# A decoder layer on eight cores: x loads first, later sine tables, norms in another order, cold matmuls with k outermost, banks and loads reordered

## The chip, the cores and the metric

The kernel runs on all eight cores of one Trainium2 chip. Each core computes two of the sixteen sequences on its own; nothing is exchanged. The metric is device microseconds of the slowest core, and its median over several runs is compared.

## The reference

One layer of a hybrid decoder, for x of 16 x 2048 x 1024 (float32):

```python
x = x + 0.5 * swiglu(rmsnorm(x, ffn1_norm), ffn1_w_gate, ffn1_w_up, ffn1_w_down)   # width 2816
h = rmsnorm(x, mix_norm)
proj = h @ w_in        # q_lat 384, kv_lat 256, k_rope 32, xc, gB, gC 1024 each, gate_logits 2048
# A: latent attention, 8 heads, QK norm, rotary part (sine and cosine of positions), causal
# B: gB * conv3(gC * xc), causal, depthwise
merged = sigmoid(gA) * (attn @ w_proj_attn) + sigmoid(gB_) * (y_B @ w_proj_conv)
x = x + merged @ w_out
x = x + 0.5 * swiglu(rmsnorm(x, ffn2_norm), ffn2_w_gate, ffn2_w_up, ffn2_w_down)
```

where swiglu(h) = (silu(h @ w_gate) * (h @ w_up)) @ w_down.

## The kernel before, in words

A core has 4096 tokens, in eight groups g of 512. x lies transposed in `xres` (128 partitions x 8 chunks x 512 tokens, float32, two buffers, g % 2). Weights are the left operand of every large matmul (128x128, bf16), the tokens of the group its moving side (512 columns). The stages are written out in `stage_order`: f1(0), f1(1), mx(0), f2(0), mx(1), f1(2), f2(1), mx(2), f1(3), f2(2), ... mx(7), f2(7): f1 and f2 are the two FFNs, mx the mixer of a group.

*The FFN* (`ffn`, L608 on). For each of 22 chunks c of the hidden width: 8 gate matmuls over k (L615) into one bank, 8 up matmuls into another, a Silu on ScalarE (L620), a product on VectorE into `actT` (L622), then the side work that `sched[c]` holds. Banks come in turn from FB = (0, 1, 2, 3). Then 8 chunks of the down projection, 22 matmuls each (L631), added to x on VectorE (L634); f1 takes the squares for the next norm there, f2 stores each finished chunk of x (`tail_store`) and then loads the same chunk of group g+2 into the same place. Both DMAs stand on SP's queue, and the load waits for the store.

*The norm.* `norm_stat` squares a chunk of x on ScalarE (L558, L562) and adds it up on VectorE (L564). `norm_finish` sums over the partitions with a matmul of ones: in float32 (`direct`, L571), or from three bf16 parts made by `norm_split` (four operations of VectorE, L584 to L588) with L575. Then Ln (L577) and Exp (L579) on ScalarE give the factor `rbc`, and `norm_apply` (L592) writes the eight chunks of `hT`. Nearly every norm is side work of the stage before it (`plain_norm`, `latent_sched`). Three are not covered: at the start, and from mx to f2 where no f1 lies between, in groups 0 and 7. There `norm_all` emits all squares and adds, then `norm_finish`, then the applies, behind the whole mixer.

*The mixer* (`mixer`). 24 convolution units of 8 matmuls (L846; banks CB_ = (5, 6, 7) in turn) between the attention's scores (L885, banks 0 to 2) and sums (L917, banks 3 and 4); then the merge (m4, L949 to L970) and the output projection (L984, eight chunks, banks 1 to 7 and 0 in this order), evicted by L988. The last work before a mixer are the transposes of queries and keys (L782, L785), from banks AB = (4, 5, 6, 7) in turn; VectorE writes them to QT and KT (L787, L790). QT, KT and other tensors have a counter of their own for what is pending (`Dep`), and the framework derives all waits from these.

*Weights.* Each piece is one DMA that POOL issues (L519), float32 in memory and bf16 in `ring`, which holds 14336 columns: seven gate-up pieces of 2048, or four to five of the others. `w_get` releases the piece used before and `w_fill` issues what then fits, in the order of use. The query, key and value weights, `uqkv` (4352 columns), are one DMA on the same queue.

*The start* (L1017 on). SP issues the parameters, then x of group 0, then x of group 1 (L1011); POOL issues seven pieces, a memset of `Vc` and uqkv. After the first norm VectorE and ScalarE make the sine and cosine tables (L1036 to L1054) in a part of `actT`, before the first product of the first FFN.

## Time and profile before

| | us |
|---|---|
| median of three runs | 3250.1 |
| lowest, highest | 3246.96, 3667.65 |
| the profiled execution | 3248.07 |
| its span, slowest core (core 1) | 3246.4 |
| spans of the other seven | 3229.6 to 3236.9 |

The profiled execution is 1.7 us longer than its span. Engines are called PE (TensorE; PEld its weight loads), DVE (VectorE), ACT (ScalarE), POOL and SP. The clock is the granted one of TensorE: 1.00 is 2.4 GHz, 0.50 is 1.2 GHz. The GB/s count what DMA wrote, so a weight piece counts as bf16. In a timeline a row is the start, the length, the engine and line, the operation, what it writes and reads, how often, and in brackets the idle time before it with what ended that.

### The profile page before, as it was taken

What the parts mean: (1) busy time and instruction counts of PE and PEld (TensorE: products, weight loads), DVE (VectorE), ACT (ScalarE), POOL (GpSimd) and SP (SyncE); (2) the same over time, 40 slices, a digit from 0 to 9 for tenths busy, and PEclk for the clock granted to TensorE, in tenths of its full rate; (3) what the DMA queues carried; (4) which work ended last, traced back from release to release, by engine and by line L of the source; (5) the groups of instructions that cost most, each with busy time, mean ns of one, the idle gap of its engine ahead of it and who ended that gap; (6) DMA issues with size and microseconds to landing.
All of it is one profiled execution on the core that took longest, in us unless ns stands there. A gap on an engine that the chain in (4) does not pass through costs nothing.

```text
span 3246.4 us, 49561 instructions; the slowest of 8 cores (3229.6 to 3246.4 us)
## 1 busy us (share of the span) xinstructions
PE 3103.7 (96%) x16837; PEld 1466.5 (45%) x16837; DVE 1358.6 (42%) x2697; ACT 1164.9 (36%) x1912; POOL 390.6 (12%) x726
## 2 busy tenths in 40 slices
PE   3999989999999999999999989999999999999989
PEld 1444434444444444454444434444444444444434
DVE  3335544553344533434335642445434344343331
ACT  2233333432326323373233321435224452235520
POOL 1110111011100111001110011101111011110010
PEclk9999989999999999999999999999999999999989
DMA  7997787899885989848898998888987869976577
GB/s 134 138 149 123 129 130 120 163 154 153 144 141 110 159 141 157 141 86 143 145 153 137 166 147 148 135 158 148 156 147 125 161 114 150 149 130 120 95 127 142
DMA packets 122788, 451.85 MB, mean 139 GB/s; under 512 B 13744, under 2 KB 14768, under 8 KB 122416
## 3 DMA queue, kind: packets, MB, share of 16 engines
q0 software_dynamic: 103824, 414.82, 79.3%
q1 hardware_dynamic: 18720, 33.85, 3.3%
q8 instruction: 143, 2.34, 0.3%
q14 instruction: 101, 0.83, 0.1%
HBM read 846.62 MB, written 16.78 MB: 266 GB/s over the span
## 4 chain that ended last, share of the span: by engine, by line
PE 90%; DMA 3%; ACT 3%; DVE 2%; issue 2%; SPq 0%; ACTq 0%; DVEq 0%
PE bank L615 38%; PE bank L631 19%; PE bank L846 9%; PE bank L984 3%; PE bank L949 3%; PE bank L965 3%; PE bank L956 3%; PE bank L885 3%; ACT actT L889 2%; PE bank L655 2%; DMA xres<-x 2%; DMA out<-xres 2%; PE bank L970 1%; PE bank L917 1%; PE bank L717 1%
## 5 line engine op out<-in xcount | busy, mean ns | idle before, releaser
L615 PE MATMUL bank<-hT,ring 128*128 128x512 bf16 x5632 | 1244.0, 381 | 22.5 <-DVE hT L592 10.2
L615 PEld LDWEIGHTS bank<-hT,ring 128*128 128x128 bf16 x5632 | 551.1, 98 | 701.7 <-issue 50.4
L519 POOL DMA_DIRECT2D ring<-ws x720 | 382.9, 534 | 2829.3 <-PE bank L615 1154.3
L631 PE MATMUL bank<-actT,ring 128*128 128x512 bf16 x2816 | 611.7, 379 | 0.0
L622 DVE TENSOR_TENSOR actT<-sg,bank 128x512 bf16<-128x512 f32 x352 | 240.4, 687 | 768.7 <-PE bank L615 537.6
L620 ACT ACTIVATE sg<-bank 128x512 f32<-128x512 f32 x352 | 208.7, 598 | 610.6 <-PE bank L615 585.4
L631 PEld LDWEIGHTS bank<-actT,ring 128*128 128x128 bf16 x2816 | 275.6, 98 | 332.2
L889 ACT ACTIVATE actT<-bank,negM 128x512 bf16<-128x512 f32 (+3 forms) x640 | 352.1, 631 | 135.2 <-PE bank L917 95.3
L846 PE MATMUL bank<-hT,ring 128*128 128x512 bf16 x1536 | 364.0, 380 | 6.1 <-DVE KT L790 2.9
L885 PE MATMUL bank<-QT,KT 96*128 96x512 bf16 (+3 forms) x640 | 206.5, 349 | 36.2 <-ACT actT L889 27.9
L634 DVE SCALAR_TENSOR_TENSOR xres<-bank,xres 128x512 f32<-128x512 f32 x128 | 88.4, 691 | 330.1 <-PE bank L631 330.0
L846 PEld LDWEIGHTS bank<-hT,ring 128*128 128x128 bf16 x1536 | 145.6, 98 | 157.7 <-issue 10.7
L562 ACT ACTIVATE sq<-xres 128x512 f32<-128x512 f32 x168 | 101.5, 627 | 285.0 <-DVE xres L634 224.4
L917 PEld LDWEIGHTS bank<-Vc,actT 128*128 128x128 bf16 x2176 | 132.4, 98 | 87.0 <-issue 6.7
L917 PE MATMUL bank<-Vc,actT 128*128 128x65 bf16 x2176 | 164.3, 193 | 1.7 <-DVE actT L892 1.3
L564 DVE TENSOR_TENSOR acc<-acc,sq 128x512 f32<-128x512 f32 x168 | 116.0, 690 | 114.9 <-ACT sq L562 105.8
L592 DVE SCALAR_TENSOR_TENSOR hT<-xres,par_sb,rbc 128x512 bf16<-128x512 f32 x192 | 133.1, 746 | 14.1 <-ACT rbc L579 14.1
L892 DVE TENSOR_TENSOR actT<-actT,trib 128x128 bf16<-128x128 bf16 x256 | 55.6, 222 | 178.3 <-ACT actT L889 177.4
L973 DVE TENSOR_TENSOR actT<-bank,actT 128x512 f32<-128x512 f32 x64 | 44.3, 692 | 193.5 <-PE bank L965 92.6
L949 PE MATMUL bank<-hT,ring 128*128 128x512 bf16 x512 | 121.6, 381 | 0.4 <-DMA ring<-ws 0.3
L965 PE MATMUL bank<-convT,ring 128*128 128x512 bf16 x512 | 121.0, 379 | 0.0
L956 PE MATMUL bank<-hT,ring 128*128 128x512 bf16 x512 | 121.0, 379 | 0.0
(118 smaller groups left out, 2135.5 us busy)
## 6 DMA issues: line engine op xcount, KB each, us to landing
ring<-ws POOLq DMA_DIRECT2D x352, 512.0 KB, 7.9
ring<-ws POOLq DMA_DIRECT2D x128, 704.0 KB, 9.3
ring<-ws POOLq DMA_DIRECT2D x64, 896.0 KB, 11.8
ring<-ws POOLq DMA_DIRECT2D x64, 768.0 KB, 9.9
ring<-ws POOLq DMA_DIRECT2D x104, 256.0 KB, 9.3
xres<-x SPq DMA_DIRECT2D x64, 256.0 KB, 9.8
out<-xres SPq DMA_DIRECT2D x64, 256.0 KB, 9.2
uqkv<-ws POOLq DMA_DIRECT2D x1, 1088.0 KB, 32.4
```

The costliest lines, as they stand in the source:

```text
L519: [lambda e, off=off, wo_=wo_, F=F: e.dma_start(out=ring[:, off:off + F], in_=ws_d[:, wo_:wo_ + F])],
L615: op("pe", lambda e, k=k, a_=a_, wv=wv, pb=pb: e.matmul(pb[:], lhsT=wv[:, a_, k, :], rhs=hT[:, k, :], start=(k == 0), stop=(k == 7)), read ...
L620: op("act", lambda e, b=b, bg=bg: e.activation(out=sg[b][:], in_=bg[:], func=AF.Silu), reads=[dbg], writes=[d_sg[b]])
L622: op("dve", lambda e, b=b, bu=bu, c=c: e.tensor_tensor(out=actT[:, c, :], in0=sg[b][:], in1=bu[:], op=ALU.mult), reads=[d_sg[b], dbu], wri ...
L631: op("pe", lambda e, kc=kc, wv=wv, ab=ab: e.matmul(ab[:], lhsT=wv[:, kc, :], rhs=actT[:, kc, :], start=(kc == 0), stop=(kc == NFC - 1)), r ...
L846: op("pe", lambda e, k=k: e.matmul(pb_[:], lhsT=wv[:, k, wi, :], rhs=hT[:, k, :], start=(k == 0), stop=(k == 7)), reads=[dw, d_hT[k]], wri ...
L885: op("pe", lambda e: e.matmul(ps[:, 0:n], lhsT=KT[0:96, h, kt * 128:(kt + 1) * 128], rhs=QT[0:96, h, c0:512], start=True, stop=True), read ...
L889: op("act", lambda e: e.activation(out=pt[pb][:, 0:n], in_=ps[:, 0:n], func=AF.Exp, scale=sc, bias=negM[:]), reads=[dps, d_negM], writes=[ ...
L917: op("pe", lambda e, j=j, jmin=jmin, pb=pb, kt=kt, h=h, Ov=Ov, last=last: e.matmul(Ov[:, j, :], lhsT=pt[pb][:, (j - jmin) * 128:(j - jmin ...
L949: op("pe", lambda e, k=k, wv=wv, pga=pga: e.matmul(pga[:], lhsT=wv[:, 12 + k, :], rhs=hT[:, k, :], start=(k == 0), stop=(k == 7)), reads=[ ...
L956: op("pe", lambda e, k=k, wv=wv, pgb=pgb: e.matmul(pgb[:], lhsT=wv[:, 20 + k, :], rhs=hT[:, k, :], start=(k == 0), stop=(k == 7)), reads=[ ...
L965: op("pe", lambda e, k=k, wv=wv, pyb=pyb: e.matmul(pyb[:], lhsT=wv[:, k, :], rhs=convT[:, k, :], start=(k == 0), stop=(k == 7)), reads=[dw ...
```

## The change

1. *Start.* SP issues x of group 0 ahead of the parameters. Before its weight pieces POOL waits for chunk 5 of x. TensorE runs 30 matmuls on a zeroed chunk into bank 7 that nothing reads. x of group 1 is loaded within the first FFN, one chunk after each of chunks 1 to 8; its norm is ten chunks later in the side work. Angles and tables are made after chunks 2, 3, 5, 6 and 8, in the place of QT, and uqkv is issued after chunk 12.
2. *Uncovered norms.* In mx(0) and mx(7), squares and adds follow the eviction of each chunk of x. The square of chunk 7 isn't added: a second float32 matmul takes it. An Ln of one column stands ahead of the norm's matmul, so that the table is loaded there.
3. *Behind them* (`cold`) the first two chunks of the FFN are done together: for each k four matmuls, into four banks, then the two evictions with their side work.
4. *Banks.* The FFN after a mixer starts with bank 1; a mixer's convolutions start with a bank that the last two transposes don't use.
5. *x loads.* The eight loads of group g+2 are issued after the eighth store.

```diff
+    def wait(self, engname, reads):
+        eng = self.E[engname]
+        self._emit_waits(eng, self._collect(eng, self._flat(reads), ()))
...
-    tA, d_tA = units[0]
-    tB, d_tB = units[1]
-    tC, d_tC = units[2]
-    tI, d_tI = units[3]
+    QT_f = QT[:].rearrange("p a b -> p (a b)")
+    tA, tB, tC, tI = [QT_f[:, i * 1024:(i + 1) * 1024].bitcast(F32) for i in range(4)]
+    d_tA, d_tB, d_tC, d_tI = [[Dep(f"tt{i}")] + d_QT for i in range(4)]
...
-    def norm_stat(xb, c, ai=0):
+    def norm_stat(xb, c, ai=0, direct=False):
...
+        if direct and c == 7:
+            return
...
+    def ln_table():
+        op("act", lambda e: e.activation(out=n_ra[:, 0:1], in_=epsT[:], func=AF.Ln), reads=[d_epsT], writes=[d_nra])
...
-            op("pe", lambda e: e.matmul(pb[:], lhsT=onesD[:], rhs=acc[:], start=True, stop=True),
-               reads=[d_ones, d_acc], writes=[dpb])
+            op("pe", lambda e: e.matmul(pb[:], lhsT=onesD[:], rhs=acc[:], start=True, stop=False),
+               reads=[d_ones, d_acc], writes=[dpb], signal=False)
+            op("pe", lambda e: e.matmul(pb[:], lhsT=onesD[:], rhs=sqb[1][:], start=False, stop=True),
+               reads=[d_ones, d_sq[1]], writes=[dpb])
...
+        ln_table()
         if stats:
             for c in range(8):
-                norm_stat(xb, c)
+                norm_stat(xb, c, 0, True)
...
+        def gu_mm(parts, ks):
+            for k in ks:
+                for (a_, wv, dw, pb, dpb) in parts:
...
+        def gu_ev(c, bg, dbg, bu, dbu):
             b = c % 2
-            (bg, dbg), (bu, dbu) = bks
-            op("act", lambda e, b=b, bg=bg: e.activation(out=sg[b][:], in_=bg[:], func=AF.Silu),
-               reads=[dbg], writes=[d_sg[b]])
-            op("dve", lambda e, b=b, bu=bu, c=c: e.tensor_tensor(out=actT[:, c, :], in0=sg[b][:], in1=bu[:], op=ALU.mult),
+            op("act", lambda e: e.activation(out=sg[b][:], in_=bg[:], func=AF.Silu), reads=[dbg], writes=[d_sg[b]])
+            op("dve", lambda e: e.tensor_tensor(out=actT[:, c, :], in0=sg[b][:], in1=bu[:], op=ALU.mult),
...
+        def parts_of(c, keep=()):
+            wt, dw = w_get(f"{f}gu{c}", keep=keep)
+            wv = wt.rearrange("p (a k m) -> p a k m", a=2, k=8)
+            return [(a_, wv, dw) + psum(FB) for a_ in range(2)]
+
+        c0 = 0
+        if cold:
+            ps = [parts_of(0), parts_of(1, keep=(f"{f}gu0",))]
+            gu_mm(ps[0] + ps[1], range(8))
+            for c in range(2):
+                gu_ev(c, *(ps[c][0][3:] + ps[c][1][3:]))
+            c0 = 2
+        for c in range(c0, NFC):
+            p = parts_of(c)
+            gu_mm(p[0:1], range(8))
+            gu_mm(p[1:2], range(8))
+            gu_ev(c, *(p[0][3:] + p[1][3:]))
...
+        i_ = pools.get(AB, 0)
+        free = [AB[(i_ + n) % 4] for n in range(2)]
+        pools[CB_] = [n for n in range(3) if CB_[n] in free][0]
...
+        pools[FB] = 1
...
+    for c in range(8):
+        load_x(0, c)
...
-    for c in range(8):
-        load_x(0, c)
+    op("dve", lambda e: e.memset(hTb[1][:, 0, :], 0.0), writes=[d_hTb[1][0]])
...
+    for i in range(30):
+        op("pe", lambda e: e.matmul(banks[7][:], lhsT=hTb[1][:, 0, 0:128], rhs=hTb[1][:, 0, :], start=True, stop=True),
+           reads=[d_hTb[1][0]], writes=[d_bank[7]])
+    fw.wait("pool", [d_x[0][5]])
...
     norm_all(0, 0, P_G1, True)
-    if ng > 1:
-        for c in range(8):
-            load_x(1, c)
...
+    def angles():
+        op("dve", lambda e: e.tensor_tensor(out=tA[:], in0=posf[:, :, None].broadcast_to([128, NTILE, 16]),
...
+    def reduce_angle(shift):
...
+    def sine(dst, d_dst):
+        op("act", lambda e: e.activation(out=dst[:], in_=tB[:], func=AF.Sin), reads=d_tB, writes=[d_dst])
+
+    def load_uqkv():
+        fw.dma("pool", s_uq, [lambda e: e.dma_start(out=uqkv[:], in_=ws_d[:, offs["uqkv"]:offs["uqkv"] + UQKV])],
+               writes=[d_uqkv])
...
-            sm_ = {}
             if nk == "f1":
                 sm_ = plain_norm(ng_ % 2, nhb, P_G1, True)
+            else:
+                sm_ = {8 + c: [L(norm_stat, xb, c, 0, True)] for c in range(8)}
             mixer(xb, hb, g, sm_)
             if nk == "f2":
-                norm_all(xb, nhb, P_G2, True)
+                norm_all(xb, nhb, P_G2, False)
...
+        cold = i == 0 or (kind == "f2" and stages[i - 1] == ("mx", g))
+        if i == 0:
+            if ng > 1:
+                nsched = {10 + n: t for n, t in sched.items()}
+                for c in range(8):
+                    def lx(c=c):
+                        fw.wait("sp", [d_act[1 + c]])
+                        load_x(1, c)
+                    nsched[1 + c] = nsched.get(1 + c, []) + [lx]
+                sched = nsched
+            for n, t in ((2, angles), (3, L(reduce_angle, 0.0)), (5, L(sine, sinT, d_sin)),
+                         (6, L(reduce_angle, 0.5 * math.pi)), (8, L(sine, cosT, d_cos)), (12, load_uqkv)):
+                sched[n] = sched.get(n, []) + [t]
         if kind == "f1":
-            ffn(xb, hb, "f1", sched, stats_after=True)
+            ffn(xb, hb, "f1", sched, stats_after=True, cold=cold)
         else:
             def tail(c, g=g):
                 store_x(g, c)
-                if g + 2 < ng:
-                    load_x(g + 2, c)
-            ffn(xb, hb, "f2", sched, tail_store=tail)
+                if c == 7 and g + 2 < ng:
+                    for c_ in range(8):
+                        load_x(g + 2, c_)
+            ffn(xb, hb, "f2", sched, tail_store=tail, cold=cold)
```

## Rows read from the trace of the kernel before

**Rows 1.** the page's busy times of each engine and their share

```profile
PE 3103.7 (96%) x16837; PEld 1466.5 (45%) x16837; DVE 1358.6 (42%) x2697; ACT 1164.9 (36%) x1912; POOL 390.6 (12%) x726
```

**Rows 2.** spans and granted clocks of cores 1 and 6

```profile
core 1: 3246.4 us, clock 0.992
core 6: 3236.9 us, clock 0.993
```

**Rows 3.** TensorE's waits, core 1: total us, times, longest

```profile
PE bank L571 <- DVE acc L564: 61.1, 3, 47.6
...
PE bank L575 <- DVE sq L587: 9.0, 1, 9.0
PE bank L615 <- DVE xres L988: 5.7, 6, 0.9
...
PE bank L846 <- DVE KT L790: 2.9, 1, 2.9
PE bank L846 <- DVE QT L787: 2.8, 4, 0.7
```

**Rows 4.** fifth mixer, cores 0 and 1: five engines' busy, clock, DMA share, GB/s

```profile
1780.00:1920.00 140.00, 136.83 (x724) 64.78 (x737) 80.19 (x170) 50.23 (x87) 17.95 (x34) 1.00 0.96 167
...
1780.00:1920.00 140.00, 128.32 (x687) 59.88 (x685) 74.38 (x163) 44.27 (x77) 15.71 (x30) 0.98 0.92 158
```

**Rows 5.** the timeline of the start: us, length, instruction, idle before it

```profile
1.56 3.84 POOL L519 DMA_DIRECT2D ring<-ws  x7 [0.86 <-POOLq L321]
...
46.07 0.63 ACT L562 ACTIVATE sq<-xres 128x512 f32<-128x512 f32 x1 [1.45 <-DMA xres<-x]
...
47.64 2.04 PE L571 MATMUL bank<-acc,onesD 128*128 128x512 f32 x2 [47.64 <-DVE acc L564]
...
52.28 11.47 PE L615 MATMUL bank<-hT,ring 128*128 128x512 bf16 x32 [2.59 <-DVE hT L592]
```

**Rows 6.** the chain of work that ended last, at the first down projection

```profile
140.81 37.99 PE bank L631 x176
```

**Rows 7.** DMA queues (packets, MB, share): 44 to 48, twice 20 to 40, 80 to 120 us

```profile
q1 hardware_dynamic: 601, 1.09, 88.5%
...
q0 software_dynamic: 598, 2.67, 81.2%
...
q1 hardware_dynamic: 608, 1.11, 22.8%
...
q0 software_dynamic: 1609, 5.85, 100.5%
```

**Rows 8.** the timeline at the first uncovered norm (mixer 0 to second FFN)

```profile
425.53 1.89 DVE L988 TENSOR_TENSOR xres<-bank,xres 128x512 f32<-128x512 f32 x3 [3.26 <-PE bank L984]
...
441.23 2.05 PE L571 MATMUL bank<-acc,onesD 128*128 128x512 f32 x2 [6.74 <-DVE acc L564]
...
443.35 1.28 ACT L577 ACT_TABLE_LOAD   x1 [3.22 <-PE bank L571]
...
446.16 5.39 DVE L592 SCALAR_TENSOR_TENSOR hT<-xres,par_sb,rbc 128x512 bf16<-128x512 f32 x8 [5.08 <-ACT rbc L579]
...
447.06 12.05 PE L615 MATMUL bank<-hT,ring 128*128 128x512 bf16 x32 [3.79 <-DVE hT L592]
...
452.36 1.28 ACT L620 ACT_TABLE_LOAD   x1 [6.30 <-PE bank L615]
...
456.37 0.42 DVE L584 CAST sq<-acc 128x512 bf16<-128x512 f32 x1
...
458.95 0.81 PE L575 MATMUL bank<-sq,onesB 128*128 128x512 bf16 x3
```

**Rows 9.** the timeline at the last uncovered norm

```profile
3124.95 15.24 PE L615 MATMUL bank<-hT,ring 128*128 128x512 bf16 x51 [3.79 <-DVE hT L592]
```

**Rows 10.** window of 2 us in the first uncovered norm, columns as rows 4

```profile
438.00:440.00 2.00, 0.00 (x0) 0.00 (x0) 1.66 (x3) 1.53 (x3) 0.00 (x0) 0.61 0.97 144
```

**Rows 11.** SyncE's timeline in the fifth mixer: last load of x

```profile
1868.71 0.33 SPq L1011 DMA_DIRECT2D xres<-x  x1
```

More of the change, by code:

```diff
@@ L605, in norm_all, with ffn @@
             norm_apply(xb, hb, gcol, c)
-    def ffn(xb, hb, f, sched, stats_after=False, tail_store=None):
+    def ffn(xb, hb, f, sched, stats_after=False, tail_store=None, cold=False):
         hT, d_hT = hTb[hb], d_hTb[hb]
-        for c in range(NFC):
-            wt, dw = w_get(f"{f}gu{c}")
-            wv = wt.rearrange("p (a k m) -> p a k m", a=2, k=8)
-            bks = [psum(FB), psum(FB)]
-            for a_, (pb, dpb) in enumerate(bks):
-                for k in range(8):
+        def gu_mm(parts, ks):
+            for k in ks:
+                for (a_, wv, dw, pb, dpb) in parts:
                     op("pe", lambda e, k=k, a_=a_, wv=wv, pb=pb: e.matmul(pb[:], lhsT=wv[:, a_, k, :], rhs=hT[:, k, :],
@@ L1041, in build_program @@
     C2 = TWO_PI - C1
-    for (shift, dst, d_dst) in ((0.0, sinT, d_sin), (0.5 * math.pi, cosT, d_cos)):
-        op("dve", lambda e, shift=shift: e.tensor_scalar(out=tB[:], in0=tA[:], scalar1=shift, scalar2=None, op0=ALU.add),
-           reads=[d_tA], writes=[d_tB])
+    def angles():
+        op("dve", lambda e: e.tensor_tensor(out=tA[:], in0=posf[:, :, None].broadcast_to([128, NTILE, 16]),
+                                             in1=par[:, None, P_INVF:P_INVF + 16].broadcast_to([128, NTILE, 16]), op=ALU.mult),
+           reads=[d_posf, d_par], writes=d_tA)
+    def reduce_angle(shift):
+        op("dve", lambda e: e.tensor_scalar(out=tB[:], in0=tA[:], scalar1=shift, scalar2=None, op0=ALU.add),
+           reads=d_tA, writes=d_tB)
         op("dve", lambda e: e.tensor_scalar(out=tI[:], in0=tB[:], scalar1=1.0 / TWO_PI, scalar2=None, op0=ALU.mult),
-           reads=[d_tB], writes=[d_tI])
-        op("dve", lambda e: e.tensor_copy(out=tC[:], in_=tI[:]), reads=[d_tI], writes=[d_tC])
+           reads=d_tB, writes=d_tI)
+        op("dve", lambda e: e.tensor_copy(out=tC[:], in_=tI[:]), reads=d_tI, writes=d_tC)
         op("dve", lambda e: e.scalar_tensor_tensor(out=tB[:], in0=tC[:], scalar=-C1, in1=tB[:], op0=ALU.mult, op1=ALU.add),
-           reads=[d_tC, d_tB], writes=[d_tB])
+           reads=[d_tC, d_tB], writes=d_tB)
         op("dve", lambda e: e.scalar_tensor_tensor(out=tB[:], in0=tC[:], scalar=-C2, in1=tB[:], op0=ALU.mult, op1=ALU.add),
-           reads=[d_tC, d_tB], writes=[d_tB])
+           reads=[d_tC, d_tB], writes=d_tB)
         op("dve", lambda e: e.tensor_scalar(out=tB[:], in0=tB[:], scalar1=-3.1415925, scalar2=3.1415925, op0=ALU.max, op1=ALU.min),
-           reads=[d_tB], writes=[d_tB])
-        op("act", lambda e, dst=dst: e.activation(out=dst[:], in_=tB[:], func=AF.Sin), reads=[d_tB], writes=[d_dst])
-    fw.dma("pool", s_uq, [lambda e: e.dma_start(out=uqkv[:], in_=ws_d[:, offs["uqkv"]:offs["uqkv"] + UQKV])], writes=[d_uqkv])
+           reads=d_tB, writes=d_tB)
+    def sine(dst, d_dst):
[3 more added lines that the diff above has]
+               writes=[d_uqkv])
     def merged(*ds):
```

3 lines of the change are left out of this document (removed).

## The prediction

> **What bounds the kernel now.** I read the busy shares first [rows 1]: TensorE is busy 96% of the span and every other engine under half of it. So only two things can give time back, idle time of TensorE and matmuls run at the lower of its two clock levels. The spans of the cores come next [rows 2]: core 1 sets the time with 3246.4 us, 9.5 us above the next one, so what only core 1 suffers counts up to 9.5 us and no more. The program's own time, 3248.07 us, is 1.7 us above the span, and 2 us below the median of 3250.1. Then TensorE's waits on core 1 [rows 3] name the places: 61.1 us in three waits for the sum of squares (47.6 of them at the start, 6.7 at each of two boundaries), 9.0 us once on norm_split, six waits of 0.95 us for an eviction of the output projection, and 2.9 + 4 x 0.7 us where a mixer's first convolution wants a bank. The window of the fifth mixer on two cores [rows 4] shows that the 9.0 us is core 1's alone: TensorE is busy 136.8 of 140 us on core 0, 128.3 on core 1.
>
> **The start.** Before, the seven first weight pieces are issued together with x [rows 5]: the last Square comes at 46.07 us, the norm's matmul at 47.64, the first weight matmul at 52.28. The down projection of the first FFN starts at 140.81 [rows 6]; I cost everything up to there as one term, since the sine stall lies in it too.
>
> Now x and the parameters go alone: 2.10 + 0.27 = 2.37 MB. A stretch that carried x almost alone moved 1.09 MB in 4 us [rows 7], 272 GB/s, so 8.7 us. With about 2.4 us until the first bytes (an estimate: one issue at 1 us and as much again) that is 11.1 us. POOL waits for chunk 5, about 8 us, and issues seven pieces in 3.84 us [rows 5]. Beside 1.11 MB of x the ring queue moved 2.67 MB at 81.2% share of 20 us, 164 GB/s of its share; 5.85 MB at 100.5% of 40 us, 146 GB/s, in this very FFN [rows 7]. I take 160, nearer to the row with a full queue: a piece of 0.524 MB takes 3.28 us, so gu1 lands at 17.7. The norm would let matmuls start at about 15.6: the last Square at 10.2, then the 6.2 us of before less the one add of 0.8 that is dropped. So the weights set the start, and the norm, the warm-up matmuls (30 x 0.43 = 13 us at the most) and the sines (3.6 us bursts on VectorE, beside 3.45 us of matmuls per chunk and two spare banks) are priced at nothing under them. Were the cover gone, the warm-up would cost up to 3 us. The 32 matmuls of the cold pair take about 8.6 us (see the norms), one wait of 1.4 follows, and chunk 2 starts at 27.7. A matmul at the upper level is 37.99/176 = 0.216 us [rows 6], a chunk 16 of them, 3.45. If TensorE set the pace, the down projection would start at 27.7 + 20 x 3.45 = 96.7.
>
> But the lead is gone: before, seven pieces lay in the ring at 52 us and x of the second group and uqkv had landed too. Now they move inside this FFN. uqkv is issued after piece 18, in the same queue: piece 19 lands at 11.1 + 20 x 3.28 + 7.7 (x, 2.10 MB at 272) + 7.0 (uqkv, 1.11 MB at 160) = 91.4, three chunks follow, 101.8. I add 2 us for the lower clock level after a wait of about 5 us and for the first down piece, which lands after it is wanted: 104. And 2 us more in the next FFN, which begins without a lead. Gain 140.8 - 104 - 2 = 35. Bounds: at 168 GB/s (the 2.67 MB over 20 us less the 1.11 MB of x at 272) TensorE nearly sets the pace, 98, gain 43; at 146, 108.5, and pieces that take 3.59 us against 3.45 cost some 4 us more after it, gain 28.
>
> **The two uncovered norms** [rows 8, 9]. Before, all eight evictions come first and then seven adds; the norm's pair starts at 441.23. Now Square and add follow each eviction on VectorE, which waits for ScalarE between the two: 0.60 (spacing of evictions) + 0.09 + 0.10 + 0.63 (Square [rows 5]) + 0.11 + 0.60 = 2.13 us a chunk, slower than the 1.73 us of eight matmuls. From 425.53 the last eviction ends at 439.6, its Square at 440.3; the add of chunk 6 ends at 439.0, so the first pair runs 439.05 to 441.1 and the new second pair to 443.15, against 443.28 before: the moved stats and the doubled matmul cancel (the clock had fallen by then [rows 10], so the pair keeps its 2.05 us). What is left is the table load of 1.28, now beside the matmuls: 1.4 us. Then the order: before, eight matmuls walk behind the applies (5.39 us for eight), and the other 24 take 12.05 - 5.1 = 6.9 us, 1.7 more than at the upper level, so some 8 at the lower one. With k outermost all 32 are dense: 8 x 0.43 + 24 x 0.216 = 8.6 instead of 12. Against that, all four banks fill at once, so chunk 2 waits for a Silu: table load 1.28 [rows 8] + 0.6, less three matmuls, 1.35 us. At the last boundary: chunk 2 came at 3124.95 + 15.24 - 19 x 0.216 = 3136.1 [rows 9], now 3123.55 + 8.6 + 1.35 = 3133.5, gain 2.6. At the first boundary norm_split of the next norm stands on VectorE between the two evictions, and TensorE's L575 behind it: before it started at 456.37, ended about 459.0, and TensorE came at 458.95, in time. Now it starts 2 us after the last cold matmul and lasts 2.6: chunk 2 at 445.65 + 8.6 + 4.9 = 459.15, against 459.6. Gain 0. Together 2.6; bounds -3 (the clock falls again in that wait) and +6 (the norm's pairs at half their time).
>
> **Banks.** pools[FB] = 1 starts the FFN on a bank long free: the six waits of 0.95 go [rows 3], 5.7 us; bounds 4 and 5.7. The down projection then ends on a score bank, but transposes and a convolution (3 us) lie before the first score. The chosen convolution bank takes away 2.9 + 2.8; in the first mixer the scores then wait some 0.5 us for QT: 5.2, bounds 4.5 and 5.7.
>
> **x loads after all stores.** Before, load c waits for store c and blocks store c+1 on SP; the last load is issued at 1868.71 on core 1 [rows 11], and the norm waits for it. Now all eight are issued just behind store 7, about 1789 us, and land by about 1810, 35 us before they are wanted. Slowest core 3246.4 to 3236.9 [rows 2]: 9.5. Bound from the other side: the burst of 2.10 MB delays the ring by 7.7 us; the convolution pieces have a margin of about 4 by my count, so up to 4 us are lost on every core.
>
> The Trainium skill ("DMA: Bandwidth & Descriptors", "Queues, rings and completion order") says that each DMA engine goes round its queues packet by packet, so two full queues alternate whatever they carry. By that the burst would take more from the ring than its bytes say; the trace agrees in part: beside a full ring x got 1.11 MB against 2.67 [rows 7]. Its effect is the third rival.
>
> **Sum.** From core 6: 3236.9 + 1.7 - 35 - 2.6 - 5.7 - 5.2 = 3190.1 us; I forecast 3190.
>
> **The rivals.**
> 1. The ring keeps up (168 GB/s or better). For it: 164 beside x [rows 7]. Against: 146 in the FFN itself. Gain at the start 43: 3182.
> 2. x or the ring start slower. For it: eight cores read at once. x at 160 GB/s, the rate taken for the ring, moves everything by 6: 3196; with a ring at 146 as well 3203.
> 3. The burst of loads starves the ring in the fifth mixer, which had its DMA at 0.92 to 0.96 share [rows 4]: 4 to 8 us on every core, 3196.
> 4. Slower than before: without a lead TensorE waits at every chunk, its clock stays at the lower level, and from chunk 9 of the first FFN through its down projection chunks cost twice: 13 x 3.45 + 8 x 4.75 = 83 us, 3273. It decides from 60 us lost, some 15 chunks. Against it: a chunk at the lower level takes 6.9 us, the ring brings a piece in 3.3, so the waits would vanish and the clock rise. The warm-up can only help it.
> 5. The cold order and moved stats bring nothing or lose (bound -3): 3195.
>
> **Chances.** Forecast 0.47 (its own range 3184 to 3197), rival 1 0.20, rival 2 0.15, rival 3 0.10, rival 4 0.01, rival 5 0.07. The range over the likely ones, with the unknown ring rate, is 3176 to 3206. 2% (about what a measurement of this kernel can tell) is 65 us, that is 3185.1: rival 1 nearly whole and a fifth of the forecast lie below it, so 0.28 faster, 0.71 within, 0.01 slower.
>
> **What would show it.** Right: the first cold matmul near 15 to 18 us; a wait of 3 to 7 us of TensorE on a ring DMA near chunk 19 of the first FFN; its down projection at 102 to 106; the pair of norms ending within 0.3 us of before, followed by no table load; a wait for norm_split of some 4 us at the first boundary; no wait of L615 on L988; no wait on L587 in the fifth mixer; spans of the cores within 5 us. Wrong: the down projection at 97 (rival 1) or above 110 (rival 2), ring waits at 1795 to 1815 us (rival 3), granted clock at the lower level in 60 to 140 us (rival 4).

## The result and the profile after

The changed kernel took 3204.0 us in its profiled execution and 3206.04 us in a second one, 0.9866 of the time of before (95% interval 0.9824 to 0.9908): about 44 us less, where 60 were forecast. The time lies inside the stated range of 3176 to 3206, at its far end. That is a gain, but less than the 2% that count as faster. Executions in which one die ran at a lower clock are left out here and below; of the experiment e11, where all were such, the other die's four cores are read.

The page of the changed kernel: the spans in its first line, then busy time by engine, with its share of the span.

```profile
span 3202.2 us, 49364 instructions; the slowest of 8 cores (3192.8 to 3202.2 us)
...
PE 3095.4 (97%) x16552; PEld 1472.7 (46%) x16873; DVE 1355.4 (42%) x2695; ACT 1164.0 (36%) x1915; POOL 390.6 (12%) x726
```

The spans now lie within 9.4 us of each other; core 1, which stood 9.5 us above the rest [rows 2], has 3197.0. TensorE's waits on the slowest core (total us, times, longest) say which steps came true (the costliest group, 82 short waits in the attention, is the same before and after):

```profile
...
PE bank L579 <- DVE acc L569: 12.6, 3, 4.8
PE bank L624 <- DVE hT L602: 7.6, 3, 2.6
PE bank L624 <- DMA ring<-ws: 6.5, 2, 4.0
PE bank L585 <- DVE sq L597: 4.1, 1, 4.1
PE bank L986 <- DVE convT L897: 3.3, 2, 1.8
PE bank L979 <- DVE convT L897: 3.3, 1, 3.3
PE bank L624 <- ACT sg L630: 2.9, 2, 1.5
PE bank L873 <- DMA ring<-ws: 2.6, 1, 2.6
```

(The numbering has moved: L571 of before is L579 with L581, L575 is L585, L615 is L624, L846 is L873, L949 and L956 of the merge are L979 and L986.) Of [rows 3], the 61.1 us for the sum of squares have shrunk to 12.6, and the 9.0 us of core 1, the six waits for L988 and the five for KT and QT at L846 are gone. New are 6.5 and 2.6 us for weights, 4.1 us for norm_split, 2.9 us for a Silu (two waits of 1.5; the one of 5.0 at the start of before is gone), and 6.6 us in which the merge waits for convT. The last was in no step of the prediction.

To see where the time went I cut every core's trace at four kinds of places: the first matmul of a down projection, of a mixer's scores, of its merge's product with convT (L995, the third group of a merge, behind two of gates), and of its output projection. The table gives the mean over the eight cores in us, so that it adds up; the last two columns belong to the last experiment.

| stretch | before | after | change | all mends | against after |
|---|---|---|---|---|---|
| start to the first down projection | 140.2 | 107.9 | -32.3 | 100.5 | -7.4 |
| from there to mixer 0's first score | 182.0 | 179.3 | -2.7 | 181.7 | +2.4 |
| mixer 0, first score to merge | 53.7 | 57.8 | +4.1 | 53.2 | -4.6 |
| first boundary (output projection 0 to down projection) | 127.3 | 129.5 | +2.2 | 117.4 | -12.1 |
| six like it with a covered norm, together | 549.2 | 542.6 | -6.6 | 542.6 | 0 |
| seven from a down projection to the next score | 1110.3 | 1106.4 | -3.9 | 1107.2 | +0.8 |
| mixers 1, 2, 3, 5, 6, 7, score to merge | 505.5 | 508.6 | +3.1 | 505.6 | -3.0 |
| mixer 4, score to merge | 53.2 | 55.7 | +2.5 | 54.8 | -0.9 |
| mixer 4, merge | 47.1 | 45.6 | -1.5 | 45.6 | 0 |
| last boundary | 106.9 | 103.6 | -3.3 | 98.4 | -5.1 |

The mean span fell by 38.3 us (3235.6 to 3197.2). The slowest core fell by 6 more: it stood 10.8 us above the mean before and stands 5.0 above it after.

How far can such a stretch be trusted? In the runs below much of the program is left as it is in the changed kernel. Where a part is untouched, its mean over the cores differs from run to run: the start by 2.4 us (107.9 here, the highest, and 105.5 to 106.7 in the seven runs that leave it alone), the first boundary by 0.8 (128.7 to 129.5), the last by 1.5 (103.1 to 104.6). The mean span of the changed kernel's second execution is 2.7 us above that of the first. A difference of such a size shows nothing by itself.

**The start**, in the timeline of core 6 (start, length, instruction, and in brackets the idle time before it):

```profile
1.88 9.37 PE L1058 MATMUL bank<-hT 128*128 128x512 bf16 x30 [1.88 <-DVE onesD L1054]
...
11.84 3.84 POOL L522 DMA_DIRECT2D ring<-ws  x7 [11.15 <-DMA xres<-x]
...
14.19 1.98 PE L579 MATMUL bank<-acc,onesD 128*128 128x512 f32 x2 [2.94 <-DVE acc L569]
...
15.96 1.88 PE L581 MATMUL bank<-sq,onesD 128*128 128x512 f32 x2
...
20.43 0.59 PE L624 MATMUL bank<-hT,ring 128*128 128x512 bf16 x2 [2.59 <-DVE hT L602]
23.56 8.77 PE L624 MATMUL bank<-hT,ring 128*128 128x512 bf16 x29 [2.54 <-DMA ring<-ws]
```

POOL issues its first piece at 11.84 us, behind 11.15 us of idle time, and not at 8 (10.7 to 11.8 on the eight cores). The norm was ready at 20.4, and the weights at 23.5. The windows of two us say why chunk 5 came late (busy us of the engines, then clock, DMA share and GB/s):

```profile
2.00:4.00 2.00, 2.00 (x6) 0.64 (x5) 0.03 (x2) 1.32 (x2) 0.00 (x0) 1.00 0.81 100
...
6.00:8.00 2.00, 2.00 (x7) 0.78 (x6) 0.00 (x0) 0.63 (x1) 0.00 (x0) 1.00 0.93 227
...
10.00:12.00 2.00, 1.24 (x6) 0.39 (x4) 1.66 (x3) 1.56 (x3) 0.16 (x1) 1.00 0.99 372
12.00:14.00 2.00, 0.00 (x0) 0.00 (x0) 1.65 (x3) 1.43 (x3) 2.00 (x4) 1.00 0.19 60
```

The 16 engines are 0.8 to 0.9 busy from the start, but move 100 GB/s first and 372 only after 10 us. Behind x comes a hole, 60 GB/s, until the first weight piece moves. Not every core looks like this. Cores 0, 2 and 5 do, but core 3, like 1 and 7, is steady from the first bytes:

```profile
2.00:4.00 2.00, 2.00 (x6) 0.65 (x5) 0.02 (x2) 1.31 (x2) 0.00 (x0) 1.00 0.86 203
...
10.00:12.00 2.00, 0.81 (x4) 0.20 (x2) 1.66 (x3) 1.20 (x3) 0.98 (x2) 1.00 0.85 295
```

The mean from 2 to 12 us is much the same, 227 GB/s on core 6 and 237 on core 3.

**The first boundary**, in the timeline of the same core:

```profile
411.62 2.05 PE L579 MATMUL bank<-acc,onesD 128*128 128x512 f32 x2 [4.81 <-DVE acc L569]
...
417.88 10.01 PE L624 MATMUL bank<-hT,ring 128*128 128x512 bf16 x31 [2.50 <-DVE hT L602]
...
429.99 0.49 DVE L594 CAST sq<-acc 128x512 bf16<-128x512 f32 x1
...
431.95 1.44 PE L585 MATMUL bank<-sq,onesB 128*128 128x512 bf16 x3 [4.07 <-DVE sq L597]
433.19 7.06 PE L624 MATMUL bank<-hT,ring 128*128 128x512 bf16 x22
```

No table load stands between the norm's matmuls and the applies, as forecast: the first cold matmul stands 25.05 us behind the start of the output projection on every core, where it stood 26.55 before. The cold pair takes 7.1 to 10.0 us on the eight cores, 9.2 in the mean. Then L585 waits 4.07 us for norm_split, and the clock falls in that wait (0.50 granted in 432 to 436 us): 22 matmuls take 7.06 us, 0.32 each, where 0.216 is the upper level's.

**The merge of mixer 0** waits for the last convolution:

```profile
340.59 0.69 DVE L897 TENSOR_TENSOR convT<-bank,actT 128x512 bf16<-128x512 f32 x1
341.43 3.10 PE L979 MATMUL bank<-hT,ring 128*128 128x512 bf16 x8 [3.28 <-DVE convT L897]
344.32 2.40 PE L986 MATMUL bank<-hT,ring 128*128 128x512 bf16 x8
```

TensorE stands 3.28 us for an eviction of VectorE, and the next two groups of eight take 3.10 and 2.40 us, where 1.89 is usual (granted clock 0.50 in 342 to 344 us). **Mixer 4** waits for a weight piece:

```profile
1783.54 1.89 PE L873 MATMUL bank<-hT,ring 128*128 128x512 bf16 x8 [2.58 <-DMA ring<-ws]
```

### The profile page after: what moved, and what is told of

It is laid out like the page before. It is cut to its first block, busy times and chain, and to the rows that moved or that the text cites. A ratio compares the mean times of both kernels' runs of the same rounds, so it can differ in the third digit from the quotient of the medians.

```text
span 3202.2 us, 49364 instructions; the slowest of 8 cores (3192.8 to 3202.2 us)
## 1 busy us (share of the span) xinstructions
PE 3095.4 (97%) x16552; PEld 1472.7 (46%) x16873; DVE 1355.4 (42%) x2695; ACT 1164.0 (36%) x1915; POOL 390.6 (12%) x726
## 4 chain that ended last, share of the span: by engine, by line
PE 91%; ACT 3%; DMA 2%; issue 2%; DVE 1%; ACTq 0%; SPq 0%; DVEq 0%; POOL 0%; POOLq 0%
PE bank L624 37%; PE bank L658 19%; PE bank L873 10%; PE bank L986 3%; PE bank L995 3%; PE bank L979 3%; PE bank L912 3%; PE bank L1014 3%; ACT actT L916 2%; PE bank L682 2%; DMA ring<-ws 2%; PE bank L1000 2%; PE bank L947 1%; PE bank L744 1%; PE bank L748 1%
## 5 line engine op out<-in xcount | busy, mean ns | idle before, releaser
L624 PE MATMUL bank<-hT,ring 128*128 128x512 bf16 x5515 | 1234.9, 381 | 23.5 <-DVE hT L602 7.6
L624 PEld LDWEIGHTS bank<-hT,ring 128*128 128x128 bf16 x5632 | 552.6, 98 | 691.8 <-issue 41.2
L658 PE MATMUL bank<-actT,ring 128*128 128x512 bf16 x2760 | 608.7, 379 | 2.9
L658 PEld LDWEIGHTS bank<-actT,ring 128*128 128x128 bf16 x2816 | 275.4, 98 | 332.3
L873 PE MATMUL bank<-hT,ring 128*128 128x512 bf16 x1460 | 346.6, 379 | 7.7 <-DMA ring<-ws 2.6
L873 PEld LDWEIGHTS bank<-hT,ring 128*128 128x128 bf16 x1536 | 145.2, 97 | 152.5 <-issue 4.4
L979 PE MATMUL bank<-hT,ring 128*128 128x512 bf16 x500 | 121.2, 382 | 4.1 <-DVE convT L897 3.3
L986 PE MATMUL bank<-hT,ring 128*128 128x512 bf16 x504 | 121.0, 380 | 3.8 <-DVE convT L897 3.3
## 6 DMA issues: line engine op xcount, KB each, us to landing
xres<-x SPq DMA_DIRECT2D x64, 256.0 KB, 12.6
```

The source lines that it names most:

```text
L624: op("pe", lambda e, k=k, a_=a_, wv=wv, pb=pb: e.matmul(pb[:], lhsT=wv[:, a_, k, :], rhs=hT[:, k, :], start=(k == 0), stop=(k == 7)), read ...
L658: op("pe", lambda e, kc=kc, wv=wv, ab=ab: e.matmul(ab[:], lhsT=wv[:, kc, :], rhs=actT[:, kc, :], start=(kc == 0), stop=(kc == NFC - 1)), r ...
L873: op("pe", lambda e, k=k: e.matmul(pb_[:], lhsT=wv[:, k, wi, :], rhs=hT[:, k, :], start=(k == 0), stop=(k == 7)), reads=[dw, d_hT[k]], wri ...
L979: op("pe", lambda e, k=k, wv=wv, pga=pga: e.matmul(pga[:], lhsT=wv[:, 12 + k, :], rhs=hT[:, k, :], start=(k == 0), stop=(k == 7)), reads=[ ...
L986: op("pe", lambda e, k=k, wv=wv, pgb=pgb: e.matmul(pgb[:], lhsT=wv[:, 20 + k, :], rhs=hT[:, k, :], start=(k == 0), stop=(k == 7)), reads=[ ...
```

## The experiments

All start from the changed kernel unless a diff says more. Stretches are medians over the cores (after: start 107.8, mixer 0 57.7, first boundary 130.3, last 103.5), with the mean of the eight spans (after: 3197.2). Timelines are those of each run's slowest core.

**e4: POOL doesn't wait for x.**

```
-    fw.wait("pool", [d_x[0][5]])
```

> POOL no longer waits for chunk 5 of x before its first seven weight pieces. Theory: x alone lands at about 13 us, and behind it a hole of 2 us passes before the first weights, so that gu1 (23.4) and not the norm (20.4) sets the start. Without the wait the pieces share the queues from 2 us: x 7 lands later, between 20 and 28 us, the norm is then last, and the first dense matmul starts at 26 to 34 us; but seven pieces have landed by then and the FFN keeps a lead of some 2 pieces more, so the wait for piece 19 shrinks. Expected: the first down projection starts between 106 and 112 us (105 to 112 now), so no clear change. Rival: x is starved as before the change (its last chunk at 40 us or later) and the down projection starts after 115 us.

The start took 120.2 us, the execution 3216.5, with a mean span of 3211.6: the rival's side (above 115) came out. The timeline shows the norm late again, with x chunks every 3.3 to 5.3 us:

```profile
14.41 0.63 ACT L565 ACTIVATE sq<-xres 128x512 f32<-128x512 f32 x1 [6.84 <-DMA xres<-x]
18.06 0.63 ACT L565 ACTIVATE sq<-xres 128x512 f32<-128x512 f32 x1 [3.02 <-DMA xres<-x]
...
35.74 2.05 PE L581 MATMUL bank<-sq,onesD 128*128 128x512 f32 x2 [2.09 <-ACT sq L565]
40.38 4.85 PE L624 MATMUL bank<-hT,ring 128*128 128x512 bf16 x11 [2.59 <-DVE hT L602]
```

Its queues from 8 to 30 us (packets, MB, share of the engines' time) show how the two streams divide the engines:

```profile
q0 software_dynamic: 768, 2.80, 76.6%
q1 hardware_dynamic: 768, 1.41, 25.1%
```

Both queues moved the same number of packets, 768. The Trainium skill ("DMA: Bandwidth & Descriptors", "Queues, rings and completion order") says that a DMA engine goes round its queues packet by packet; this trace agrees, to the packet. x packets carry 1.84 KB, those of the weights 3.65, and take a quarter of the time, so x gets 64 GB/s, a chunk in 4.1 us. The wait is thus worth 12 us at the start and 14 in the mean span. The rest of the gain at the start, 20 us (139.9 to 120.2), belongs to the other edits there together: x ahead of the parameters, x of group 1, uqkv and the sines later, the cold order. Which of them brings it wasn't tried.

**e9: POOL waits for chunk 2 instead.**

```
-    fw.wait("pool", [d_x[0][5]])
+    fw.wait("pool", [d_x[0][2]])
```

> POOL waits for chunk 2 of x instead of chunk 5. Theory: with chunk 5 the DMA engines stand nearly idle for 2 us between x and the first weights, and gu1 comes 3 us after the norm; without any wait x is starved (start 13 us later). Chunk 2 lands at about 8.5 us, so the first weights move from about 11 us on, as x ends. Expected: the first cold matmuls dense at 20.5 to 21.5 us instead of 21 to 23.6, the first down projection 1 to 3 us earlier (104 to 106, median of the cores). Rival: three chunks of x in flight beside full weight queues are starved again (x 7 at 17 us or later) and it starts later than 108.

Start 103.2, better than expected (104 to 106), though against the seven runs above the gain is some 3 us and not 4.6; mean span 3193.9.

```profile
9.30 3.84 POOL L522 DMA_DIRECT2D ring<-ws  x7 [8.61 <-DMA xres<-x]
...
20.73 8.32 PE L624 MATMUL bank<-hT,ring 128*128 128x512 bf16 x30 [0.20 <-DMA ring<-ws]
```

TensorE waits 0.20 us for the second piece instead of 2.54, and the norm's pair ends at 17.3 us against 17.8: the hole is closed and x isn't late.

**e6: without the warm-up.** The 30 matmuls that nothing reads are left out; no output depends on them.

```
-    for i in range(30):
-        op("pe", lambda e: e.matmul(banks[7][:], lhsT=hTb[1][:, 0, 0:128], ...), ...)
```

> Leaves out the 30 warm-up matmuls. Theory: the weights set the start (gu1 at 23.4), and the clock has fallen again before the first cold matmul (granted clock 0.50 at 22 to 24 us), so the warm-up buys nothing: the norm's two pairs take 4.1 us instead of 3.7, still ahead of the weights, and the first down projection starts at 105 to 109 us as now. Rival: warmth bought at the start lasts (the pair of cores with the clock up begins its FFN at the upper level); then the first down projection starts 1.5 to 3 us later.

Start 106.7, mean span 3197.9: no effect that shows (with them, the seven runs above have 105.5 to 106.7).

```profile
14.08 2.04 PE L579 MATMUL bank<-acc,onesD 128*128 128x512 f32 x2 [14.08 <-DVE acc L569]
```

The first pair of norm matmuls takes 2.04 us without them and 1.98 with them: in the kernel with them TensorE has stood idle for 2.94 us by then.

**e7: uqkv later**, behind the third chunk of the first down projection.

```
-                         ... (8, L(sine, cosT, d_cos)), (12, load_uqkv)):
+                         ... (8, L(sine, cosT, d_cos)), (NFC + 2, load_uqkv)):
```

> uqkv is issued behind the third down chunk of the first FFN, not behind chunk 12. Theory: uqkv's 1.11 MB in the ring's queue is what TensorE waits for at piece 19 (4 us, plus some 1 us at the lower clock level). Expected: the first down projection starts 3 to 6 us earlier, at 102 to 105 us, no wait for the ring near chunk 19; from there to the first mixer 179.3 us plus 0 to 3, since down pieces and uqkv together are over the rate. Net 2 to 5 us faster. Rival: the ring is simply behind (its pieces take 3.6 us each); then the wait moves into the down projection and the next FFN and the sum of both stretches stays at 287.

Start 101.6, but the next stretch 181.8 instead of 179.3: together 283.4 against 287.1. The mean span, 3193.2, agrees with 4 us. But in the six other runs that leave both stretches alone they took 284.8 to 286.0 together (means; 283.7 here), so only 1 to 2 us are surely the edit's. The wait at chunk 19 is gone, so uqkv was its cause; a wait of 2.2 us for a weight piece in the down projection (L658) has come instead.

**e2: norm_split ahead of the cold pair.** The first side work, norm_split and its matmuls' inputs, is emitted before the 32 matmuls instead of between the evictions.

```
+            if sched.get(0):
+                sched = dict(sched)
+                for t in sched.pop(0):
+                    t()
             ps = [parts_of(0), parts_of(1, keep=(f"{f}gu0",))]
```

> The side work of chunk 0 (norm_split in the second FFN of group 0) is issued ahead of the cold pair. Theory: the first boundary loses since norm_split lies between the evictions of the pair and L585 behind it on TensorE. Expected: the wait of L585 (4.1 us) goes, chunk 2 then waits only 1.5 us for the Silu as at the last boundary, the clock does not fall again, and from the output projection of mixer 0 to the down projection of the second FFN it takes 126 to 127 us instead of 130.5. Rival: the loss is the cold order itself (the pair takes 10 us, not 8.6); then it stays above 129.

First boundary 123.1, 7.2 us less by the medians and 5.9 by the means, more than was expected (126 to 127); mean span 3190.7. The timeline:

```profile
416.22 8.75 PE L624 MATMUL bank<-hT,ring 128*128 128x512 bf16 x32 [2.51 <-DVE hT L602]
...
424.81 0.81 PE L585 MATMUL bank<-sq,onesB 128*128 128x512 bf16 x3
426.44 10.52 PE L624 MATMUL bank<-hT,ring 128*128 128x512 bf16 x48 [0.82 <-ACT sg L630]
```

The wait of 4.07 us is gone, so the clock stays up (48 matmuls in 10.52 us, 0.219 each): 4.1 for the wait less 0.8 that now goes to the Silu, and some 2.4 for L585 and the matmuls behind it at the upper level. That is 5.7 of the 5.9. The cold pair itself takes 8.75 us here and 10.0 in the timeline of after, but that is one core against another: over the cores it is 8.3 to 9.9 us here, 9.0 in the mean, against 9.2.

**e8: the cold order only at the start.** The two boundaries go chunk by chunk as before, with the moved squares, the doubled matmul and the early table.

```
-        cold = i == 0 or (kind == "f2" and stages[i - 1] == ("mx", g))
+        cold = i == 0
```

> The cold pair only in the very first FFN; at both boundaries the FFN starts chunk by chunk as before the change, behind the moved stats and the early table load. Theory: the cold order saves 2 to 3.4 us of matmuls at each boundary and costs 1.5 us (Silu), at the first one 4.1 us and a fall of the clock. Expected: first boundary (output projection to down projection) 125.5 to 126.5, against 127.4 before, 130.2 changed and 123.1 with norm_split ahead; last boundary 105 to 105.6 against 106.9 before and 103.5 to 104.2 changed. Rival: the moved stats are what costs; then the first boundary stays at 129 or more.

First boundary 125.0, last 106.0, within half a us of what was expected; mean span 3193.4. Against before (127.3 and 106.9) the rest of part 2 thus gains 2.3 and 0.9 us. The cold order itself costs 5.3 us at the first boundary, where norm_split is side work of its first chunk, and gains some 2 at the last, where there is none.

**e10: each add one chunk behind its square.** VectorE no longer waits for ScalarE in the middle of a chunk.

```
-                sm_ = {8 + c: [L(norm_stat, xb, c, 0, True)] for c in range(8)}
+                sm_ = {8 + c: [L(norm_sq, xb, c)] for c in range(8)}
```

(`norm_sq` squares chunk c and then adds chunk c-1; the second matmul takes chunk 7 as before.)

> In mixers 0 and 7 the add of chunk c stands behind the eviction of chunk c+1, so that VectorE does not wait for the Square of the same chunk. Theory: eviction, Square and add in a row make 2.13 us a chunk against 1.73 us of matmuls, which eats what moving the stats was to bring; now a chunk takes 1.3 us of VectorE. Expected: TensorE's wait for the norm's first pair falls from 4.8 us to 1 to 2 (chunk 6's add is ready at the end of the evictions), the norm ends 2.5 to 4 us earlier; first boundary 130.2 to 126 to 128, last 103.5 to 100 to 101.5. Rival: the norm's own length (two pairs of 2.05 us) and the clock decide; then less than 1 us at each.

First boundary 123.8, last 98.3, both better than expected (126 to 128 and 100 to 101.5); mean span 3184.0, 13.2 less, the most that any single edit gave. The norm's pairs on one core:

```profile
404.82 1.10 PE L595 MATMUL bank<-acc,onesD 128*128 128x512 f32 x2 [1.54 <-DVE acc L575]
404.87 1.28 ACT L589 ACT_TABLE_LOAD   x1
405.76 1.02 PE L597 MATMUL bank<-sq,onesD 128*128 128x512 f32 x2
```

The wait falls from 4.81 to 1.54 us, and because it is short the clock is still up: 1.10 and 1.02 us instead of 2.05 and 1.92. So 3.3 for the wait and 1.9 for the pairs, 5.2 a boundary, and the cold pair behind them takes 7.1 to 8.75 us on the eight cores. The wait of 4.07 us for norm_split stands here as it did.

**e1: convolution banks as before.** The three lines that choose the first bank are taken out.

```
-        i_ = pools.get(AB, 0)
-        free = [AB[(i_ + n) % 4] for n in range(2)]
-        pools[CB_] = [n for n in range(3) if CB_[n] in free][0]
```

> Undoes the choice of the first convolution bank alone. Theory: the choice moves the last convolution unit of mixers 0, 1, 3, 5 and 7 from bank 7 to bank 5 or 6, which the merge (m4) wants first or second, while its eviction still stands in the deferred list. Expected: the waits of L979 and L986 for convT L897 (3.3 us once, 1.8 and 1.5) go, and mixer 0 from its first score to the first matmul on convT takes 4.5 us less than in the changed kernel (57.7 to about 53.2); mixers 1 and 5 take 1.6 to 2 less. In exchange the waits of 2.9 and 4 x 0.7 at the mixers' starts come back. In all 3 to 6 us less. Rival: the longer mixers come from weight pieces that arrive late after the start without a lead; then mixer 0 keeps its 57.7 us.

The old waits return and the new ones are gone (TensorE's waits on one core):

```profile
PE bank L873 <- DVE KT L817: 2.9, 1, 2.9
...
PE bank L873 <- DVE QT L814: 2.8, 4, 0.7
```

Mixer 0 takes 52.8, mixers 1 and 5 63.6 and 63.7; its start stretch goes back to 183.2. In means over the cores, the three lines gain 3.5 us in that stretch and 0.9 ahead of each of mixers 1, 3, 5 and 7, 6.9 in all, and lose 4.7, 2.0 and 1.6 in mixers 0, 1 and 5, 8.2 in all. The waits came and went as expected, and the rival is out: with the same weights mixer 0 did not keep its 57.7. The 3 to 6 us less in all were a miss: by the stretches it is 1.3, and the mean span of 3195.1, 2.1 less, is within what it varies by.

**e5: three mends** (the merge starts two banks before the last convolution's, norm_split early as in e2, x load c-3 behind store c).

```
-        pools[ALLB] = 5
+        last = CB_[(pools[CB_] - 1) % 3]
+        pools[ALLB] = last - 2
...
-        pools[FB] = 1
+        pools[FB] = 1 if last == 7 else 0
```

> Three mends together: the merge takes its banks so that its third one is the bank of the last convolution unit (and the FFN after it starts with bank 1 or 0 to fit), the side work of chunk 0 stands ahead of the cold pair, and the load of x chunk c follows store c+3. Theory (sizes from the stage medians so far): mixer 0 from 57.7 to 53.2, mixers 1 and 5 1.6 less each, mixer 3 unchanged, the first boundary from 130.2 to 123 to 124, mixer 4 from 55.7 to 53 with no core waiting for x; with the start at 106 to 108 the slowest core comes to 3181 to 3188 us, time 3183 to 3190, ratio 0.979 to 0.982. Rival: the new order of the merge's banks meets another late eviction (a head's sum on bank 4, the transposes), and the mixers keep half of their loss: 3190 to 3195.

A miss in the sum, near what the rival said: 3195.5 to 3198.1 us over four runs, ratio 0.9844 (0.9815 to 0.9873). Mixer 0 and the first boundary came out as expected (52.5, 123.8). But mixers 1 and 5 stayed at 65.5, mixers 3 and 7 grew by 1.5, and the merges of 1, 3 and 5 went from 45.9 to 46.7. The waits of its slowest core name the new places:

```profile
PE bank L579 <- DVE xres L1023: 10.8, 2, 5.4
...
PE bank L984 <- DVE attn_tok L957: 5.6, 4, 1.7
```

Two banks below the last convolution's lies bank 4, on which the attention's sums have just ended: the merge's first gate matmul (L984 here) waited for attn_tok instead of for convT. The norm's matmul (L579) waits 5.4 us for an eviction of the output projection (L1023) where it waited 4.8 for the sum of squares. The releaser says that the shifted order ends on its bank; no run tried that apart. The last boundary took 105.3 for 103.5, which e6, where it is untouched, did too (105.2).

**e11: merge banks in an order of their own, x load one chunk behind its store.** The merge keeps to banks 5 to 7 first, in an order in which the last convolution's comes last of the three; then 0 to 4.

```
+        last = CB_[(pools[CB_] - 1) % 3]
+        MB = {7: (5, 6, 7), 6: (5, 7, 6), 5: (6, 7, 5)}[last] + (0, 1, 2, 3, 4)
...
-                if c == 7 and g + 2 < ng:
-                    for c_ in range(8):
+                if g + 2 < ng:
+                    for c_ in ([c - 1] if 1 <= c < 7 else [6, 7] if c == 7 else ()):
```

> The merge takes the three convolution banks in the order in which they come free (5,7,6 or 6,7,5, then 0 to 4), and the load of x chunk c stands behind store c+1. Theory: the bank rotation costs 4.5, 2, 0, 1.6 us in mixers 0, 1, 2, 5 because the merge wants the last convolution's bank first or second; in this order no other bank is touched. Expected: mixer 0 53.2 or less, mixer 1 63.6, mixer 5 63.7, the starts of the mixers and the merge as in the changed kernel (179.3, 43.4, 45.9 us), so 7 us less than changed in all. Mixer 4: 53 to 54 us and no core waiting for x (with the burst 55.7; with the loads interleaved 52.8, but a core may wait 9 us). Rival: the load one behind is as slow as the interleaved one and a core waits for x; or the burst was not what cost 2.4 us and mixer 4 stays at 55.7.

All as expected. The four cores have spans of 3180.9 to 3183.7 us, 14 less in the mean than the same four of after. Mixer 0 takes 52.6, mixers 1 and 5 63.6 with merges of 45.6, and mixer 4 52.8, while the mixer starts keep their gain. Both ends of the rotation are free.

**e3: x loads behind each store, as before**, with the rest of the change.

```
-                if c == 7 and g + 2 < ng:
-                    for c_ in range(8):
-                        load_x(g + 2, c_)
+                if g + 2 < ng:
+                    load_x(g + 2, c)
```

> Loads of x again behind each store, as before the change. Theory: the burst of eight loads is what makes L873 wait 2.2 to 3.2 us for the ring on every core in mixer 4, and the interleaved order is what makes single cores wait about 9 us for the last chunk. Expected: the wait for the ring in mixer 4 goes on all cores; the last load is issued at 1810 to 1850 us, and on at least one core TensorE waits for norm_split in mixer 4 (5 to 12 us), or none does and the slowest core is 2 to 3 us faster. Rival: the wait comes from the weights alone (four pieces in the ring); then it stays.

Mixer 4 takes 52.8 us on every core (52.80 to 52.83) against 55.7, and the wait for weights there is gone. In this run no core waited for x either, though the last load was issued at 1795 to 1816 us. Mean span 3192.8. So the burst costs 2.9 us on every core, and what it insures against didn't occur in this run. (In the kernel before it is common: 12 of its 13 executions whose cores are on record here have one to three of them some 10 us above the rest, and none of e3's has.)

**e12: all mends**: e9, e7, e10, e2, and e11's two.

> All mends that held: POOL waits for chunk 2, uqkv behind the third down chunk, adds one chunk behind, norm_split ahead of the cold pair, the merge's banks in the order in which they come free, x loads one behind. If the parts add up (medians of the stages against the changed kernel): start 108 to 99 to 101, with up to 3 of it given back in the stretch to mixer 0; mixer 0 57.7 to 53; first boundary 130.2 to 117 to 120; mixers 1 and 5 2 less each; mixer 4 55.7 to 53; last boundary 103.5 to 98.5. Together 30 to 35 us less on the slowest core: span 3168 to 3174, time 3170 to 3176, ratio to the kernel before 0.975 to 0.978. Rival: parts of the start do not add, since the ring's rate bounds it (22 pieces, x, uqkv in sum); then the start gains 4 and not 8, 3174 to 3180.

Three of four runs took 3170.38, 3170.88 and 3173.13 us, within the expected range, the fourth 3190.37, with two cores at a clock of 0.989 and 20 us behind the rest; the ratio over the four is 0.9783 (0.9752 to 0.9814) to the kernel before. It is faster than both kernels; whether it is 2% faster than the one before, the interval leaves open. The cores:

```profile
core 0: 3166.7 us, clock 0.996
...
core 4: 3168.5 us, clock 0.997
...
core 7: 3168.7 us, clock 0.997
```

Their mean span is 3166.4, 30.8 us less than after; the table's last column says where: 5.0 in the first two stretches, 4.6 in mixer 0, 12.1 and 5.1 at the boundaries, the rest in the mixers. Mixer 4 keeps 54.8 where e11 had 52.8; why, wasn't looked into. The clock, 0.991 to 0.995 after, is 0.996 to 0.997.

## Why the prediction was off, point by point

The places and signs of most steps held; the sum missed because three terms (the start, the first boundary, x loads) were mis-sized and one effect, the other end of the bank rotation, was missing.

- **The start: a mis-sized term.** It said gain 35 and the down projection at 104; it came at 104.5 to 112.0, a gain of 32.3 in the mean, where 36.8 was set, less what follows. "POOL waits for chunk 5, about 8 us" failed: x ran at 227 to 237 GB/s in the mean and not at 272, and chunk 5 came so late that POOL issued at 10.7 to 11.8, with the hole behind it. The second piece landed at 23.5 us on core 6, and not at 17.7. The norm was late too, 20.4 for 15.6: 1.9 of it is the second pair of float32 matmuls (L581), which the working of the start left out. The mechanism held: the weights set the pace, the norm was just ahead of them, and the wait at piece 19 was 4.0 us (forecast 3 to 7). The missing lead cost 1.3 us in the next stretch (e1's 183.2 against the 181.9 of before), where 2 were set. So 31.0 for 35. Rival 2, x slower, is what happened, in kind and not in size (it set 160 GB/s); its 3196 carried only the start.
- **The first boundary: a term with the wrong end taken.** "Gain 0" rested on 8.6 us for the cold pair and on the upper level behind the wait for norm_split. It was 10.0 us on core 6 and 9.2 in the mean, and the clock fell in the 4.07 us wait; the bound of -3 was given for just this, and the mean is +2.2 (median +3.0). e2 shows that without this wait the clock stays up behind it, and e10 that behind a shorter wait for the norm the pair takes 8.3 in the mean.
- **The last boundary**: forecast 2.6, measured 3.3 (2.3 to 3.8 with the other runs that leave it alone). Right. The Silu wait was 1.47 (forecast 1.35):

```profile
3091.73 3.61 PE L624 MATMUL bank<-hT,ring 128*128 128x512 bf16 x16 [1.47 <-ACT sg L630]
```

  The gain of 1.4 by the table load held at both boundaries (26.55 to 25.05, at the last on all cores but one).
- **Banks, part one (pools[FB] = 1)**: forecast 5.7; the six stretches gave 6.6. Right.
- **Banks, part two: the step that failed.** "The chosen convolution bank takes away 2.9 + 2.8 ... 5.2." That it did, and more: the table's rows that hold the mixers' starts (2.7 and 3.9) give 6.6, or 7.9 without that 1.3. But 24 convolutions go round three banks, so whoever chooses the first also chooses the last. Before it was always bank 7, and the merge took 5 and 6; after it was 5 in mixer 0 and 6 in mixers 1, 3, 5 and 7 (in 3 and 7, the longest, it cost nothing that shows). The merge's first matmuls then wait for the last eviction of VectorE, and where the wait is 3.28 us the clock falls as well. e1 shows the exchange, e11 that it can be had for nothing. I had asked what lies on the chosen bank before, and not who wants the last one after. Of 7.9 gained, 7.2 were given back; by e1, 8.2 for 6.9. Either way nothing to speak of is left of the 5.2. (The 0.5 us that the first mixer's scores were to wait for QT are 0.6.)
- **x loads**: core 1's stall went, as forecast, and its 9.5 us of the slowest core became 5.9 of spread and 1.5 in the mean. Rival 3 came beside it: between 1762 and 1784 us the ring got 2.26 MB where the same stage of core 1 had 2.76 before, and every core waited (2.58 us on core 6). From 1770 to 1774 us the queues of core 6 moved (packets, MB, share):

```profile
q1 hardware_dynamic: 496, 0.91, 89.7%
q0 software_dynamic: 15, 0.03, 5.7%
```

  So for 4 us the ring got next to nothing, though POOL had issued two pieces at 1769.25; core 0 looks the same, on most others both queues moved about 85 packets. e3 shows that the wait is the burst's doing; which part of it each of the two sharings has stays open. I had written up to 4 us for this and put none into the sum.
- **The warm-up** was priced at nothing, and e6 found nothing.

Against the profiled 3248.07 the forecast was 58 and the result 44.1. The 14 between them, to 0.3: start 4.0, first boundary 2.2, convolution banks 4.5 (0.7 for 5.2), the burst 2.5, and core 1's stall 2.1 (7.4 for 9.5: 5.9 less spread and 1.5 in the mean of mixer 4's merge), less 1.6 that the last boundary and pools[FB] gave above their terms. The start is the least certain of these: in the runs that leave it alone it came 1.2 to 2.4 us earlier than in this one.

## What to carry to other kernels

When work is rotated over buffers, follow both ends: who frees the first one, and who needs the last one. Side work between two engines is best left one step behind, so that neither waits within the step; a wait that this shortens to 1.5 us here also kept TensorE's clock, which added 1.9 us to the 3.3 of the wait. And a load that must come first should be given the engines alone, but only as long as the next stream needs to start: here three chunks of x, not six.

## What was not expected of the hardware

- x alone from the start went at 100 GB/s in the us 2 to 4, 227 at 6 to 8 and 372 at 10 to 12 on core 6, with the DMA engines 0.81 to 0.99 busy all the while, and at 203, 217 and 295 in the same windows on core 3. In both cases, and on all eight cores, the last chunk had landed by 12.6 us.
- Two full queues moved exactly the same number of packets, 768 and 768 in 22 us, at 76.6% and 25.1% of the engines' time: the bytes went as the sizes of the packets, 2 to 1, and the time 3 to 1, whichever of the two was needed first.
- The float32 pair of the norm took 2.05 us after a wait of 4.81 us and 1.10 after one of 1.54. What a wait costs here is its length and again up to 2.3 us in the matmuls behind it.
- After 30 matmuls to 11.25 us, the pair at 14.19 took 1.98 us, as long as without them (2.04). In the kernel of all mends it stood at 13.13, 1.88 us behind them, and took 1.10:

```profile
13.13 1.10 PE L595 MATMUL bank<-acc,onesD 128*128 128x512 f32 x2 [1.88 <-DVE acc L569]
```

  The same matmuls seem to help when the gap behind them is short, though no run here shows that alone.
